# Both mixing gates as one 2x2 product of quarters by seven products, from the third output tile on

**Profile.** One profiled execution on the slowest core, in us unless ns is written; L12 is line 12 of the kernel. 1 busy time (PEld: TensorE's weight loads), 2 busy tenths in 40 slices (PEclk: granted clock), 3 DMA queues, 4 the chain that ended last, 5 costly groups with the idle time before them and its releaser, 6 DMA issues.

```text
span 1676.2 us, 21936 instructions
## 1 busy us (share of the span) xinstructions
PE 1668.7 (100%) x7770; PEld 1389.9 (83%) x7770; DVE 945.7 (56%) x1652; ACT 615.7 (37%) x1167; POOL 969.2 (58%) x597
## 2 busy tenths in 40 slices
PE   9999999999999999999999999999999999999998
PEld 7888888888888888887888888888888888888887
DVE  7876322156652554166768444438667967775244
ACT  5556311243221222145633322323523137765022
POOL 7555566656666666756756555546664663333654
PEclk9999999999999999999999999999999999999999
DMA  6322222222333332333222222222232221111222
GB/s 212 88 63 89 88 100 100 90 99 88 101 101 100 100 100 100 103 100 113 89 88 75 76 90 99 75 82 88 101 100 73 99 89 51 51 51 64 90 98 77
DMA packets 57335, 152.63 MB, mean 91 GB/s; under 512 B 16928, under 2 KB 17056, under 8 KB 57248
## 3 DMA queue, kind: packets, MB, share of 16 engines
q1 hardware_dynamic: 56240, 149.63, 27.0%
q10 hardware_dynamic: 1008, 1.84, 0.3%
HBM read 149.35 MB, written 2.10 MB: 90 GB/s over the span
## 4 chain that ended last, share of the span: by engine, by line
PE 99%; ACT 0%; DVE 0%; DMA 0%; issue 0%; SPq 0%; ACTq 0%; POOLq 0%; POOL 0%
PE bank L959 29%; PE bank L961 29%; PE bank L960 29%; PE bank L1869 1%; PE bank L1712 1%; PE bank L1709 1%; PE bank L1708 1%; PE bank L1425 1%; PE bank L1426 1%; PE bank L1429 1%; PE bank L1154 1%; PE bank L979 0%; PE bank L1326 0%; PE bank L1322 0%; PE bank L1323 0%; PE bank L1164 0%
## 5 line engine op out<-in xcount | busy, mean ns | idle before, releaser
L863 POOL TENSOR_TENSOR w_lo<-raw,w_hi 128x1024 fp32r<-128x1024 f32 (+2 forms) x275 | 641.5, 2333 | 23.0
L861 POOL TENSOR_SCALAR w_hi<-raw 128x1024 fp32r<-128x1024 f32 (+2 forms) x275 | 285.4, 1038 | 625.0 <-issue 476.8
L959 PE MATMUL bank<-op_hi,w_hi 128*128 128x512 f32 x964 | 378.9, 393 | 0.2 <-DVE r L2741 0.2
L961 PE MATMUL bank<-op_hi,w_lo 128*128 128x512 f32 x964 | 375.9, 390 | 0.0
L960 PE MATMUL bank<-op_lo,w_hi 128*128 128x512 f32 x964 | 375.6, 390 | 0.0
L959 PE MATMUL bank<-r,w_hi 128*128 128x512 f32 x856 | 339.6, 397 | 0.1
L961 PE MATMUL bank<-r,w_lo 128*128 128x512 f32 x856 | 334.2, 390 | 0.0
L960 PE MATMUL bank<-r,w_hi 128*128 128x512 f32 x856 | 333.8, 390 | 0.0
L961 PEld LDWEIGHTS bank<-op_hi,w_lo 128*128 128x128 f32 x964 | 181.0, 188 | 38.1
L959 PEld LDWEIGHTS bank<-op_hi,w_hi 128*128 128x128 f32 x964 | 181.3, 188 | 36.9 <-POOL w_lo L845 0.6
L960 PEld LDWEIGHTS bank<-op_lo,w_hi 128*128 128x128 f32 x964 | 181.3, 188 | 35.8
(11 more groups left out here) (350 smaller groups left out, 2300.8 us busy)
## 6 DMA issues: line engine op xcount, KB each, us to landing
raw<-in_weights SPq DMA_DIRECT2D x267, 512.0 KB, 3.2
out<-h SPq DMA_DIRECT2D x8, 256.0 KB, 2.0
h<-in_x SPq DMA_DIRECT2D x3, 512.0 KB, 8.0
raw<-in_weights SPq DMA_DIRECT2D x8, 128.0 KB, 2.6
raw<-in_weights SPq DMA_DIRECT2D x6, 160.0 KB, 2.5
cst<-in_consts SPq DMA_DIRECT2D x1, 832.0 KB, 11.0
raw<-in_weights SPq DMA_DIRECT2D x3, 256.0 KB, 3.2
rope_cos<-in_p ACTq DMA_DIRECT2D x3, 256.0 KB, 3.6
```

What stands on the lines that cost most here:

```text
L861: pool.tensor_scalar(hi, raw[:, r, at:w], 1.0, 0.0, ALU.mult, ALU.add).then_inc(hi_ready, 1)
L863: pool.tensor_tensor(lo, raw[:, r, at:w], hi.bitcast(F32), ALU.subtract).then_inc(split_ready, 1)
L959: pe.matmul(o, ah, bh, start=start, stop=False, skip_group_check=skip)
L961: return pe.matmul(o, al, bh, start=False, stop=stop, skip_group_check=skip)
```

**Starting point.**

| | us |
|---|---|
| median of 3 runs | 1677.93 |
| lowest, highest | 1677.8, 1679.37 |
| the profiled execution, its own time | 1678.03 |
| its span in the profile | 1676.2 |
| TensorE busy (7770 matmuls) | 1668.7 |
| GpSimd busy | 969.2 |
| VectorE busy | 945.7 |
| ScalarE busy | 615.7 |

**Computes.**

```python
z = u @ w_in[i]
a_b, a_c, a_x, q_lat, kv_lat, k_rope, gate_a, gate_b = jnp.split(z, split_pts, axis=-1)
...
ya = ya @ w_a_out[i]
...
yb = ob @ w_b_out[i]
mixed = jax.nn.sigmoid(gate_a) * ya + jax.nn.sigmoid(gate_b) * yb
h = h + _rmsnorm(mixed @ w_o[i], g_mix_post[i])
```

**Change tried.** The weights of both gates for one tile (1024 rows, two times 128 columns) are taken as a 2x2 matrix of quarters (upper and lower 512 rows by gate a and gate b), and the tokens as a 2x2 matrix as well (upper and lower 512 features by early and late 256 tokens). Their product is formed from seven products of sums of quarters in place of eight products of quarters. Each of the seven is four blocks of three matmuls with 256 tokens. VectorE forms four sums of weight quarters in PSUM (`seven_sum`), ScalarE rounds all seven weight operands (`seven_high`), VectorE takes the remainders of the four sums (`seven_low`), and GpSimd those of the three plain quarters, ahead of the outputs' unit. The products accumulate in two banks; ScalarE copies partial results away between them (`seven_kept`: `k1`, `k2`, `k5`), and VectorE adds them back (`u`, `g`). The sums of token quarters are formed once, in a new stage `tmix` before the third tile, on VectorE and ScalarE. Tiles 0 and 1 keep the old form. The loop over tiles is unrolled; the two outputs of a tile are as before.

```diff
-        total = nc.alloc_sbuf_tensor_at("total", [P, 3 * T], F32R, offset=nc.sbuf_base)
+        total = nc.alloc_sbuf_tensor_at("total", [P, 12 * T], F32R, offset=nc.sbuf_base)
...
+        def gate_unit(m):
+            return U0["mix"] + 3 * m
+
+        def seven_slot(m, t):
+            s = m % 2
+            at = ((s, 0), (s, 1), 1, 9, (1 - s, 0), (1 - s, 1), 1)[t]
+            if t in (2, 3, 6):
+                return [total[:, x * T:(x + 1) * T].rearrange("p (k n) -> p k n", n=P) for x in (at, at + 1)]
+            return w_hi[:, at[0], 4 * at[1]:4 * at[1] + 4], w_lo[:, at[0], 4 * at[1]:4 * at[1] + 4]
+
+        def seven_flat(m, t):
+            return [x.rearrange("p k n -> p (k n)") for x in seven_slot(m, t)]
+
+        def weight_quarter(m, row, column):
+            return raw[:, (gate_unit(m) + row) % RAW, column * T:(column + 1) * T]
+
+        def seven_source(m, t):
+            return (weight_quarter(m, 0, 0), ps[4][:, :], ps[5][:, :], weight_quarter(m, 0, 1), ps[4][:, :], ps[5][:, :], weight_quarter(m, 1, 1))[t]
+
+        def seven_tokens(t, k):
+            if t in (1, 4):
+                return (first_hi[:, k], first_lo[:, k]) if t == 1 else (third_hi[:, k], third_lo[:, k])
+            x = (op_hi[:, k], op_lo[:, k]) if t == 0 else (op_hi[:, 4 + k], op_lo[:, 4 + k]) if t in (3, 5) else (mixed_hi[:, k], mixed_lo[:, k])
+            some = LATE_HALF if t in (5, 6) else EARLY_HALF
+            return x[0][:, some], x[1][:, some]
+
+        both_bank, apart_bank = ps[1], ps[0]
...
-            split_rounds((first, rank_round - 1))
+            split_rounds((first, gate_unit(GATED[0]) // RAW))
+            for m in GATED:
+                for t in (0, 3, 6):
+                    hi, lo = seven_flat(m, t)
+                    pool.wait_ge(part_hi, parts_before(m, SEVEN) + t + 1)
+                    low = pool.tensor_tensor(lo, seven_source(m, t), hi.bitcast(F32), ALU.subtract)
+                    if t < SEVEN - 1:
+                        low.then_inc(raw_part, 1)
+                    else:
+                        low.then_inc(split_ready, 2)
+                u = gate_unit(m) + 2
+                pool.sem_inc(hi_ready, 2)
+                pool.wait_ge(landed[u % RAW], 16 * (u // RAW + 1 - missing(u)))
+                pool.wait_ge(*product_done(m, 1))
+                split(u, u % RAW, False)
+            after = -(-U0["wo"] // RAW)
+            for u in range(U0["wo"], after * RAW):
+                pool.wait_ge(landed[u % RAW], 16 * (u // RAW + 1 - missing(u)))
+                split(u, u % RAW, True)
+            split_rounds((after, rank_round - 1))
...
+            def seven(m, t, out, start=False, stop=False):
+
+                hi, lo = seven_slot(m, t)
+                if t == 6:
+                    pe.wait_ge(split_ready, gate_unit(m) + 2)
+                elif t in (0, 3):
+                    pe.wait_ge(raw_part, parts_before(m, 2) + t // 3 + 1)
+                else:
+                    pe.wait_ge(sum_part, parts_before(m, 4) + {1: 1, 2: 2, 4: 3, 5: 4}[t])
+                for k in range(4):
+                    x_hi, x_lo = seven_tokens(t, k)
+                    mm = split_mm(out, hi[:, k], lo[:, k], x_hi, x_lo, start and k == 0, stop and k == 3, True)
+                if t < SEVEN - 1:
+                    mm.then_inc(part_done, 1)
+                else:
+                    mm.then_inc(unit_done, 2)
+
+            def gate_pair(m):
+                both, early, late = both_bank[:, EARLY_HALF], apart_bank[:, EARLY_HALF], apart_bank[:, LATE_HALF]
+                seven(m, 0, both, start=True)
+                seven(m, 1, late, start=True)
+                pe.wait_ge(a.sem, a.at(f"k1{m}"))
+                seven(m, 2, both)
+                seven(m, 3, early)
+                pe.wait_ge(a.sem, a.at(f"k2{m}"))
+                seven(m, 4, both)
+                pe.wait_ge(a.sem, a.at(f"k5{m}"))
+                seven(m, 5, late, stop=True)
+                pe.wait_ge(d.sem, d.at(f"u{m}"))
+                seven(m, 6, both, stop=True)
 
             u = U0["mix"]
             pe.wait_ge(split_ready, u + 3)
             blocks(ps[4][:, :], u % 2, [(k, k) for k in range(2)], op_hi, op_lo, stop=False)
             attn_d = d
-            a, d, z = enter(pe, "pe", "mix", ())
+            a, d, z = enter(pe, "pe", "mix", (), "attn")
             blocks(ps[4][:, :], u % 2, [(k, k) for k in range(2, KD)], op_hi, op_lo, start=False).then_inc(unit_done, 1)
             unit(u + 3, (u + 3) % 2, 5)
             pe.wait_ge(attn_d.sem, attn_d.at(f"clo_{JC - 1}"))
             for m in range(2):
                 mix_out(u + 4 + m, (u + m) % 2, m)
...
+            for m in GATED:
+                pe.wait_ge(d.sem, d.at(f"gb{m - 1}"))
+                gate_pair(m)
+                pe.wait_ge(d.sem, d.at(f"lo{m - 2}"))
+                mix_out(gate_unit(m) + 2, m % 2, m)
 
             mix_d = S["mix"]["dve"]
-            mix_last = KD // 2 - 1
...
+            def seven_high(m, t):
+                first = m == GATED[0]
+                if t in (0, 1):
+                    act.wait_ge(*((unit_done, gate_unit(m) - 1) if first else product_done(m - 1, 4 + t)))
+                elif t in (4, 5):
+                    act.wait_ge(unit_done, gate_unit(m))
+                elif t == 6:
+                    act.wait_ge(*product_done(m, 2))
+                elif first:
+                    act.wait_ge(td.sem, td.total)
+                else:
+                    act.wait_ge(*product_done(m - 1, 6 if t == 2 else 3))
+                if t in (0, 3, 6):
+                    act.wait_ge(*gate_landed(gate_unit(m) + t // 6))
+                else:
+                    act.wait_ge(sum_ready, parts_before(m, 4) + {1: 2, 2: 2, 4: 3, 5: 4}[t])
+                act.activation(seven_flat(m, t)[0], seven_source(m, t), ACT.Copy).then_inc(part_hi, 1)
+
+            def seven_kept(name, m, t, o, x):
+                act.wait_ge(*product_done(m, t))
+                a.done(act.activation(o, x, ACT.Copy), f"{name}{m}")
...
+            for m in GATED:
+                seven_high(m, 0)
+                if m == GATED[0]:
+                    gate_sigmoid(m - 1)
+                    seven_high(m, 1)
+                else:
+                    seven_high(m, 1)
+                    gate_sigmoid(m - 1)
+                seven_high(m, 2)
+                seven_high(m, 3)
+                both = both_bank[:, EARLY_HALF]
+                seven_kept("k1", m, 0, kept_both[:, EARLY_HALF], both)
+                seven_high(m, 4)
+                seven_high(m, 5)
+                seven_kept("k2", m, 2, kept_both[:, LATE_HALF], both)
+                mixed_high(m - 1 if m > GATED[0] else m - 2)
+                seven_kept("k5", m, 3, kept_late(m), apart_bank[:, LATE_HALF])
+                seven_high(m, 6)
...
+            def seven_sum(m, n):
+                before = parts_before(m, 4)
+                if n == 0:
+                    dve.wait_ge(*gate_landed(gate_unit(m)))
+                    dve.wait_ge(*gate_landed(gate_unit(m) + 1))
+                elif n == 1:
+                    dve.wait_ge(sum_ready, before + 1)
+                o, x, y = ((ps[4], weight_quarter(m, 1, 0), weight_quarter(m, 1, 1)), (ps[5], ps[4][:, :], weight_quarter(m, 0, 0)),
+                           (ps[4], weight_quarter(m, 0, 0), weight_quarter(m, 1, 0)), (ps[5], weight_quarter(m, 0, 1), ps[5][:, :]))[n]
+                dve.wait_ge(sum_part, before + n - 2 + 1 if n >= 2 else before)
+                dve.tensor_tensor(o[:, :], x, y, ALU.subtract if n else ALU.add).then_inc(sum_ready, 1)
+
+            def seven_low(m, t):
+                hi, lo = seven_flat(m, t)
+                dve.wait_ge(part_hi, parts_before(m, SEVEN) + t + 1)
+                dve.tensor_tensor(lo, seven_source(m, t), hi.bitcast(F32), ALU.subtract).then_inc(sum_part, 1)
+
...
+            for m in GATED:
+                if m == GATED[0]:
+                    gate_scaled(m - 1, (unit_done, U0["mix"] + 3), (unit_done, U0["mix"] + 4))
+                    sync(d, f"gb{m - 1}")
+                seven_sum(m, 0)
+                seven_sum(m, 1)
+                if m > GATED[0]:
+                    gate_scaled(m - 1, (d.sem, d.at(f"g{m - 1}")), product_done(m - 1, 6))
+                seven_low(m, 1)
+                seven_sum(m, 2)
+                seven_low(m, 2)
+                seven_sum(m, 3)
+                seven_low(m, 4)
+                mixed = m - 1 if m > GATED[0] else m - 2
+                mix_both(mixed)
+                seven_low(m, 5)
+                dve.wait_ge(*product_done(m, 4))
+                sync(a, f"k5{m}")
+                add(d, f"u{m}", both_bank[:, LATE_HALF], both_bank[:, EARLY_HALF], kept_late(m))
+                mix_low(mixed)
+                dve.wait_ge(*product_done(m, 5))
+                sync(a, f"k2{m}")
+                add(d, f"g{m}", apart_bank[:, :], apart_bank[:, :], kept_both)
+                if m == GATED[0]:
```

(168 more changed lines are left out.)

**After the run.** Slower: a run takes 0.85% more time than it did.

The kernel after the change takes 1693.32 us (median of 4 runs, 1689.82 to 1693.42) against 1677.87 us before (median of 4 runs as well): a ratio of 1.0085, 95% interval 1.0067 to 1.0102, or 15.4 us slower. Of the four executions, three at a granted clock of 0.997 took 1693.28 to 1693.42 us and one at 0.999 took 1689.82. The profiled execution took 1693.35 us, with a span of 1691.5 us and a granted clock of 0.997.

A forecast was written before the change was run, and what follows sets the result against it. TensorE was taken to bound the mixing stage. To 1677.9 us the forecast added 7.8 (1.3 net loss per tile over six tiles) and 1 for the token combinations: about 1687 us, range 1679 to 1696.

The forecast's parts named there:

- TensorE bounds the stage and gains only 0.8 us a tile: Mixing stage: TensorE busy throughout a 16.32 us tile; 84 shorter matmuls, 10.1 us, replace 48 gate matmuls, 10.9 us.
- A chain from the fourth product to the outputs' weights: Each new-form tile: 6.4 us serial ScalarE and GpSimd work against 4.3 us of TensorE products left; TensorE waits 2.1 us.
- VectorE's work of some 11 us a tile fits beside this: Within each new-form tile: VectorE's sums, some 11 us of work, fit beside TensorE's products and the serial chain.
- The entry to the third tile, the first in the new form, costs 1 us: Before the third tile: about 13 us of VectorE token combinations mostly hide behind second-tile gates and first outputs; 1 us allowed.
- The other side: Mixing tiles: chain shorter or output-weight split hidden, TensorE never waits, 4.8 us gained, 1673 us; faster by over 0.2% given 0.15.

**Why the prediction was right, and the term that was off.**

The main cause of the slowdown is a serial chain through ScalarE and GpSimd at the end of each of the six tiles in the new form: from the fourth of the seven products over the rounding of the seventh product's weights and their remainder to the split of the weights of the tile's two outputs. For it TensorE stands still 1.67 us, six times. With GpSimd splitting the output weights ahead of the seventh product's remainder, and nothing else changed, the kernel took 1682.63 us in place of 1693.32: 10.7 of the 15.4 us lost.

- **TensorE bounds the stage and gains only 0.8 us a tile.** Right. The forecast was 16.32 us less 10.9 plus 10.1, or about 15.5 us. With the waits out of the way a tile takes 15.54 us. An eighth of the columns is saved, but 84 matmuls at 0.120 us replace 48 at 0.227, since halving the columns doesn't halve the time of one. The Trainium skill, "TensorE: Matmul & The Clock Gate", section "Back-to-back issue gap", gives 262 cycles for 256 columns and 518 for 512 as the gap of a single matmul, an estimate of 109 and 216 ns at 2.4 GHz; for a sustained stream of weight loads and matmuls it gives about 131 ns at 512 columns. The trace, with a weight load for every matmul, shows 120 and 227 ns: about 11 ns above the first pair and far above the last figure, and it is the trace that decides.
- **A chain from the fourth product to the outputs' weights.** Right in every link. The forecast was 6.4 us of chain against 4.3 us of products that TensorE has left, so a wait of 2.1 us; the trace shows 6.0 us from the end of the fourth product's last matmul (229.05 + 0.28) to the outputs (235.31), and a wait of 1.67 us. Rounding the seventh product's weights earlier on ScalarE, which cuts the chain at its other end, shortened the waits to 0.3 us and the kernel to 1682.01 us. The forecast was a net loss of 1.3 us a tile; it was 17.44 - 16.32 = 1.12.
- **VectorE's work of some 11 us a tile fits beside this.** Right within the tiles: VectorE is busy for 11.0 us of 17.44, with the scaling and mixing that it did before (4.07 us a tile), and none of TensorE's waits there is for it.
- **The entry to the third tile, the first in the new form, costs 1 us.** This is the term that was mis-sized, and it is most of the 6 us by which the time lies above the forecast of 1687 us: 4.2 us of waits and 2.1 of lost clock in place of 1. (The six tiles lost 1.1 us less than forecast, and a later stretch at half clock, told below, added 1.7.) The range of the forecast did allow for an entry that stalls by a few microseconds. TensorE waited 3.15 and 1.01 us there. With the remainders of the token sums formed for 8 columns only, the kernel took 1687.98 us, 5.3 less. Three things were left out. First, the token sums were put at 13 us of VectorE; they ran from 182.6 to 200.8 us, with two waits for ScalarE of 0.8 us between them, and four subtractions with both operands in SBUF took 1.39 us on average in place of 0.41, 3.9 us more in all, since three of them ended only when a GpSimd operation had. Second, the scaling of the second tile's gates, which TensorE waits for, stands behind the token sums in VectorE's order. Third, the stop cost the clock: granted 0.50 until about 210 us, some 2.1 us more. That shortening the entry removes the long stop and the lowered clock is shown (the short wait stayed, at 0.9 us); how much of the entry GpSimd's share or VectorE's order alone makes was read from the trace and not tried by itself.
- **The other side**, no waits and 4.8 us gained, did not come about. The saving inside a tile was there, 0.78 us; but with the split of the output weights moved ahead and the token remainders for 8 columns only, the kernel took 1675.95 us, just 2.1 us under the kernel before. Waits of 1.5 us were left at the entry, and the remaining 1.1 of the 4.7 us was not traced.

The parts add up nearly, as the profiled execution shows them: 10.0 us of waits for the split, 4.2 at the entry, 2.1 of lost clock there, less 6 x 0.78 of saved TensorE work, make 11.6 us, and six times 0.23 us (TensorE's 15.77 us a tile with the wait, 15.54 without) make 13.0. By the end of the output projection the trace after stands 13.6 us behind. Another 1.7 us come later, far from the change: the granted clock falls to 0.50 once more around 778 us in the profiled execution, where before it stayed at 1.00. Why it falls there was not found: TensorE has no wait near it.

**What to carry to other kernels.**

Work that is taken from the bounding engine is paid for with order on the others: look for the first transfer or split that now stands behind a late operand in an in-order queue, and put the one that depends on nothing late ahead of it. Before trading long matmuls for shorter ones, read the spacing of both lengths from the trace; the saving in columns is not the saving in time. At the entry to a new form, count what must be ready before the first matmul, operations that stand still beside another engine's and work queued ahead of what is waited for included, since a stop there can cost the clock as well.

**What the runs showed of the hardware.**

A VectorE subtraction of two SBUF tiles, 0.41 us alone, took 1.20, 1.38 and 2.56 us when a GpSimd operation was under way, each ending 0.3 us behind GpSimd's; with one operand in PSUM it took 0.43 beside the same. The Trainium skill, "SBUF — State Buffer", section "SBUF: two separate sides", says that a VectorE operation with two SBUF inputs and a GpSimd operation that reads SBUF exclude each other for the whole instruction; the trace agrees.

TensorE's granted clock fell from 2.4 to 1.2 GHz about a stop of 3.15 us. In the kernel after the change it fell when matmuls had been running again for over a microsecond (0.72 between 203 and 204 us); in the kernel with the split of the output weights moved ahead it was at 0.52 between 201 and 202 us already, in the middle of the same stop. Six stops of 1.67 us left it at 1.00.
